# Value tiles' PSUM copies at the head of ScalarE's rounds, and the second head pair's query projection at steps 1 to 4 of the first pair

**Profile.** The page is one execution under the profiler, slowest core; times in us unless marked ns, Lnnn a source line. Parts: engine busy times, 40 slices in busy tenths (PEclk is TensorE's granted clock), DMA queues, the critical chain, the costliest instruction groups (busy, mean ns, idle before and its releaser), DMA issues. The chain is left out here.

```text
span 2191.5 us, 27695 instructions
## 1 busy us (share of the span) xinstructions
PE 2123.9 (97%) x10640; PEld 1748.4 (80%) x10640; DVE 1162.9 (53%) x1317; ACT 877.7 (40%) x1386; POOL 785.9 (36%) x639
## 2 busy tenths in 40 slices
PE   7999999999998989999999999999999999999996
PEld 7888888888887777778778787778888888888885
DVE  7744444458685255553356543154954444447787
ACT  6433333335453544442322343334533333335444
POOL 2664656475461000000231100001274646547364
PEclk9999999999999999999999999999999999999998
DMA  4332333387453011112232341042142323339545
GB/s 144 96 135 96 123 109 115 114 282 224 143 175 107 10 32 31 30 30 68 68 97 78 125 154 48 10 135 87 46 138 96 135 96 115 116 130 331 178 125 173
DMA packets 138309, 249.06 MB, mean 114 GB/s; under 512 B 11393, under 2 KB 76946, under 8 KB 132546
## 3 DMA queue, kind: packets, MB, share of 16 engines
q1 hardware_dynamic: 138178, 247.29, 34.5%
HBM read 182.18 MB, written 62.98 MB: 112 GB/s over the span
## 5 line engine op out<-in xcount | busy, mean ns | idle before, releaser
L1717 PE MATMUL ps<-xc,wg 128*128 128x512 f32 x1176 | 457.7, 389 | 2.7 <-issue 2.7
L1718 PE MATMUL ps<-xc,wg 128*128 128x512 f32 x1176 | 457.5, 389 | 0.0
L1719 PE MATMUL ps<-xc,wg 128*128 128x512 f32 x1176 | 457.5, 389 | 0.0
L2361 DVE TENSOR_TENSOR d_op<-d_raw,d_op 128x1024 fp32r<-128x1024 f32 (+1 forms) x154 | 221.3, 1468 | 111.8 <-ACT d_op L1198 111.1
L1717 PEld LDWEIGHTS ps<-xc,wg 128*128 128x128 f32 x1176 | 220.8, 188 | 49.2 <-issue 3.5
L1719 PEld LDWEIGHTS ps<-xc,wg 128*128 128x128 f32 x1176 | 220.8, 188 | 46.0
L1718 PEld LDWEIGHTS ps<-xc,wg 128*128 128x128 f32 x1176 | 220.8, 188 | 45.5
L1728 PE MATMUL ps<-d_op 128*128 128x512 f32 x616 | 240.2, 390 | 0.7 <-DVE d_op L2361 0.7
L1729 PE MATMUL ps<-d_op 128*128 128x512 f32 x616 | 239.7, 389 | 0.0
L1730 PE MATMUL ps<-d_op 128*128 128x512 f32 x616 | 239.7, 389 | 0.0
L1198 ACT ACTIVATE d_op<-d_raw 128x1024 fp32r<-128x1024 f32 (+1 forms) x154 | 140.5, 936 | 188.9 <-DMA d_raw<-in_w_ff_down 65.4
(11 more groups left out here) (324 smaller groups left out, 4062.2 us busy)
## 6 DMA issues: line engine op xcount, KB each, us to landing
w_raw<-in_w_ff_gate SPq DMA_DIRECT2D x22, 1024.0 KB, 6.7
w_raw<-in_w_ff_up SPq DMA_DIRECT2D x22, 1024.0 KB, 5.2
hid_dram<-hid SPq DMA_DIRECT2D x22, 1024.0 KB, 4.6
sums_dram<-h_sums SPq DMA_DIRECT2D x22, 1024.0 KB, 3.9
d_raw<-in_w_ff_down SPq DMA_DIRECT2D x88, 256.0 KB, 5.3
d_raw<-sums_dram SPq DMA_DIRECT2D x88, 256.0 KB, 3.5
d_raw<-hid_dram SPq DMA_DIRECT2D x66, 256.0 KB, 4.9
raw<-in_w_mix_in SPq DMA_DIRECT2D x24, 512.0 KB, 4.0
```

The source lines that it names most:

```text
L1717: mm(acc, hi, x_hi, start=STARTS[q] and k == 0, stop=False, skip_group_check=True)
L1718: mm(acc, hi, x_lo, start=False, stop=False, skip_group_check=True)
L1719: last = mm(acc, lo, x_hi, start=False, stop=k == 3, skip_group_check=True)
L2361: op = ve.tensor_tensor(lo, src, f32(hi), ALU.subtract)
```

**Starting point.**

| what | value |
| --- | --- |
| time, median of 3 runs | 2194.84 us (2192.85 to 2196.35) |
| profiled execution: time, span | 2193.26 us, 2191.5 us |
| TensorE matmuls busy | 2123.9 us (97% of the span) |
| VectorE busy | 1162.9 us (53%) |
| ScalarE busy | 877.7 us (40%) |
| GpSimd busy | 785.9 us (36%) |
| TensorE clock granted, mean | 0.995 of full speed |
| TensorE busy from 800 to 850 us | 47.77 us of 50 |

**Reference program.**

```python
y = swiglu(rms_norm(x, g_ff1_pre), w_ff1_gate, w_ff1_up, w_ff1_down)
x = x + 0.5 * rms_norm(y, g_ff1_post)
y = hybrid_mixer(rms_norm(x, g_mix_pre), w_mix_in, ...)      # the change acts here
x = x + rms_norm(y, g_mix_post)
...

def hybrid_mixer(h, w_in, ...):
    z = h @ w_in
    fq, fk, fv = ...                       # 8 heads of 64 each, columns of z
    log_f = log_sigmoid(z[..., OFF_FF:OFF_GQ] + b_f)
    o_fox = head_rms_norm(forgetting_attention(fq, fk, fv, log_f), g_fox_out)
    ...

def forgetting_attention(q, k, v, log_f):  # causal, by blocks of 128 queries
    c = cumsum(log_f)
    for i in range(S // 128):
        s = q_i @ k[:L].T * dh ** -0.5 + c_i - c[:L]
        o_i = softmax(where(causal, s, -inf)) @ v[:L]
```

**Modification.** ScalarE copies a value tile out of PSUM at the head of its round and not at its end. In the first pair the 24 products of the second pair's query projection go from steps 7 to 11 (5, 5, 5, 5 and 4) to steps 1 to 4 (6 each); the last 6 products of the first pair's own key projection go from step 1 to step 0, before the first scores; and the split of the second pair's query weights goes from steps 3 (ScalarE) and 4 (VectorE) to just ahead of the first step. The other pairs keep their order.

```diff
@@ ScalarE, ff_2
                 for s in range(NT + 3):
+                    if f == 0 and s >= 8:
+                        keep_v(s - 8)
                     if s < NT:
                         square1(bd, s)
...
                         high_h(bd, s - 3)
-                    if f == 0 and s >= 8:
-                        keep_v(s - 8)
@@ ScalarE, attend_fox
-                if p < PAIRS and a in (3, 6):
+                if p < PAIRS and a in ((3, 6) if p else (6,)):
                     high_s(S_Q + 2 * p + (2 if a == 3 else 3))
@@ ScalarE, ahead of the steps
             exponents(1)
+            high_s(S_Q + 2)
             for g in range(FOX_N + 4):
                 attend_fox(g)
@@ TensorE, project_next
-                if 7 <= a < 12:
+                if p == 0 and 1 <= a < 5:
+                    project(nxt, 0, 7, 6 * (a - 1), 6 * a)
+                if p > 0 and 7 <= a < 12:
                     project(nxt, 0, 7, 5 * (a - 7), min(5 * (a - 6), 24))
...
                 if p == 0 and a == 0:
-                    project(here + 1, 1, 1, 6, 18)
-                if p == 0 and a == 1:
-                    project(here + 1, 1, 1, 18)
+                    project(here + 1, 1, 1, 6)
@@ VectorE, attend_fox
-                if p < PAIRS and a in (4, 7):
+                if p < PAIRS and a in ((4, 7) if p else (7,)):
                     low_s(S_Q + 2 * p + (2 if a == 4 else 3))
@@ VectorE, ahead of the steps
             keep_decay(1)
+            low_s(S_Q + 2)
             for g in range(FOX_N + 4):
                 attend_fox(g)
```

**Effect.** The kernel now needs 0.53% less time.

| | before | with the change |
| --- | --- | --- |
| median, runs beside each other | 2195.6 us (4 runs) | 2181.76 us (4 runs, 2179.8 to 2182.43) |
| the same, timed again later | 2193.34 us (11 runs) | 2182.44 us (5 runs) |
| ratio to before, 95% interval | | 0.9947, 0.9935 to 0.9959 |
| profiled execution: time, span | 2193.26 us, 2191.5 us | 2182.21 us, 2180.5 us |
| TensorE matmuls busy | 2123.9 us | 2120.3 us |

The ratio is a gain of 0.53%, or 11.6 us of 2195.6, with an interval of 9.0 to 14.3 us; the later timing gave 0.9948 (0.9935 to 0.9960). The forecast was a gain of 9.3 us and a time of 2185.5 us, with 2182.5 as the low end of its range.

The account below looks back on a forecast made before the run. TensorE was taken to bound the kernel, so time is gained only where it waits: 7.6 us at the value tiles plus about 1.7 us net in the first pair, together 9.3 us, giving 2185.5 us, range 2182.5 to 2190.0.

Parts of the forecast that it names:

- both places: Where TensorE waits: at the value tiles for ScalarE's copies, and in the first pair; 7.6 us and net about 1.7 us.
- shares of 7.6 and 1.7 us: Predicted gains: 7.6 us at the value tiles, about 1.7 us net in the first pair, together 9.3 us.
- way to slower: Steps 7 to 11 lose 5.5 us, TensorE's clock drops for as much, value tiles wait anew for rows: about 2200 us.
- 6.0 us of waits: Value tiles: TensorE waits three times for ScalarE's copies, 6.0 us in all, expected to go.
- 1.6 us of slow products: Value tile 2 after the long wait: 7.19 us against tile 3's 5.56 us; these 1.6 us should go too.
- The 7.6 us that the sum had for the value tiles: Value tiles: waits for ScalarE's copies, 6.0 us, and slow products after the long wait, 1.6 us, both gone.
- the rows for the turns follow early enough: Value tiles: rows that the turns need come early enough for no new wait, by the author's reading; no size given.
- 1.4 us in the wait for the transfer: First pair: six more projection products before the first scores fill 1.4 of the 1.9 us wait for row sums' DMA.
- 1.5 us in steps 2 to 4: First pair: eighteen products (4.1 us) go where TensorE waits 2.6 us, mostly for VectorE's probability copies; 1.5 us counted.
- 1.2 us lost in steps 7 to 11: First pair: 24 products (5.5 us of filling) leave; waits for exponentials and copies can reopen, 1.2 us counted lost.

**Why the prediction was right, and where its sum was short.**

**The main cause.** The gain comes from the value tiles. TensorE waited for ScalarE's copies of the finished tiles, and the copies stood at the end of ScalarE's rounds. With the copies alone moved to the heads of the rounds, TensorE's way from the first value product to the first gate product took 58.24 us, against 66.56 us before and 58.21 us with the whole change: 8.3 us, and a gain in time of 7.5 us (4.8 to 10.3). With the first pair's new order alone the kernel gained 2.2 us (0.2 to 4.4) and that way took 66.48 us. The forecast named both places and the direction, and its shares of 7.6 and 1.7 us came out as 8.35 and 2.31 us in the trace. Both were short, and the sum had no term for the clock in the first pair, which its way to slower alone speaks of.

**The wait and the half clock behind it.** The prediction took 6.0 us of waits and 1.6 us of slow products behind the longest. With only the first copy moved, the tile behind the long wait began 0.79 us after the turn ahead of it, ran 5.54 us instead of 7.19, and the way shortened by 66.56 - 61.42 = 5.1 us, of which about 3.6 are the wait and about 1.6 the slow products. In the three executions with the wait of 3.3 us the clock was at half behind it (0.50 to 0.56 granted over 3.5 us, and 7.19, 7.11 and 8.20 us for the tile), in the five without it was not (5.54 us). The waits of 1.3 us left the clock alone in all executions that have them. The Trainium skill says the same of waits in "TensorE: Matmul & The Clock Gate", section "HAM oscillation — how this bites in real kernels": a wait that is long enough drops TensorE's clock, and the work behind it begins slowly. The rows here agree: half the clock after 3.3 us, none lost after 1.3 us.

**The term that was too small.** The 7.6 us that the sum had for the value tiles measured 8.35 us. The wait list counts idle time from the modelled end of the products ahead, 1.03 us after the last turn's start, while the next product would have started 0.79 us after it. From start to start, the gaps ahead of the three tiles were 4.36, 2.36 and 2.36 us before and 0.79 us after: 6.7 us and not 6.0.

**No new wait for the rows.** The prediction assumed that the rows for the turns follow early enough. They do: with the change, the three tiles that waited before start 0.78 to 0.79 us after the turns ahead of them, and the only waits for rows in this stretch are those of before (2.3 us in all, ahead of the first value tile).

**The first pair.** The prediction counted 1.4 us in the wait for the transfer, 1.5 us in steps 2 to 4, and 1.2 us lost in steps 7 to 11: 1.7 us net. It measured 2.31 us. Eighteen products more, 18 x 0.227 = 4.1 us of work, lengthened the way from the first scores to the first turn back (TensorE's transpose of finished attention rows, step 5) by 14.49 - 12.14 = 2.35 us, so 1.75 us ran in waits; the rest of the pair shortened by 50.37 - 45.71 = 4.66 us where 24 x 0.227 = 5.45 us of products left it, so 0.8 us came back as waits. With the six products in the transfer's wait, 1.4 us, this is the whole. The prediction gave no working for its 1.5 and 1.2 us; that they missed by only 0.25 and 0.4 us is in part luck. That first term is only worth something together with the second: with the key products alone moved, a wait of 1.11 us for the first exponential opened, and the values of step 4 came 0.1 us earlier.

**The way to slower** that the prediction named, that steps 7 to 11 lose all 5.5 us of filling as waits, the clock drops and the value tiles wait anew, did not come: of 5.45 us 0.8 came back, the clock granted was 1.00 through these steps, and no value tile waited anew for rows.

**What stays open.** The two parts explain 8.35 + 2.31 = 10.7 us, which lies inside the measured 9.0 to 14.3 us; whether there is more, these intervals do not show. What there may be more of is the clock in the first pair. In five profiled executions with the query products left in steps 7 to 11, the pair took longer by 4.0, 1.6, 1.5 and 0.3 us in four, with the clock down among its first steps, and in one it held; in three with them in steps 1 to 4 it held each time. With the rest of the change in place and the query products left late the kernel took 2187.86 us and not 2182.44, 5.4 us more, where the pair's own way in the profiled executions was 2.5 us longer; and the clock granted over the whole kernel was 0.991 to 0.994 in those seven runs, against 0.995 or 0.996 in the five of the whole change. So it is likely that the filling keeps the clock. But part of that loss can lie elsewhere: 2.2 us of the difference between the two profiled executions lay at the gate products, in code that both share. How often the clock falls in either order, and behind which wait, stays open: with the first copy alone moved, the first scores behind the 1.92 us wait for the transfer already ran slowly (0.60 granted from 767 to 770 us), while the same wait left the clock at 1.00 before the change.

**What to carry to other kernels.**

Ask of each copy out of PSUM what stands ahead of it on its engine: a copy whose tile is long done should not stand behind work that waits for another engine, and a long wait on TensorE costs more than its length when the clock falls with it (3.6 us of wait brought 1.6 us of slow products, once 2.7). Read such gains from start to start and not from listed idle times, where ends are modelled. Filling products were worth most here in the steps whose transposes or values wait for the other engines' chain; take them from steps whose own work covers that chain, and move the pieces together, since a piece that fills one wait can open the next.

**What was not expected.**

The same code ahead of the change and behind it takes different times from execution to execution, in steps that look like the clock. The 32 small gate products and what follows up to the forget rows' transposes took 14.87, 16.48 or 18.06 us (within 0.01 us) in eight executions, whatever the kernel. Stretches of the first profile with the change, at these products:

```profile
723.00:728.00 5.00, 5.00 (x35) 4.42 (x34) 0.00 (x0) 4.46 (x5) 0.00 (x0) 0.82 0.00 0
728.00:733.00 5.00, 5.00 (x13) 3.94 (x13) 2.44 (x2) 4.95 (x8) 0.00 (x0) 0.50 0.00 0
733.00:737.00 4.00, 4.00 (x19) 3.29 (x18) 0.00 (x0) 3.97 (x6) 0.00 (x0) 1.00 0.49 131
```

TensorE has no wait here, the products come one behind the other, and still the granted clock (the third number from the end) falls to half; the gate products use 17 of 128 rows. In these rows a busy engine was thus no guard of its clock; whether the few rows are the reason, no run here shows. When the fall is short or absent, the projection behind runs at 0.23 us a product from the start; in the two executions with 14.87 us, 0.9 us of the gain went into a new wait for VectorE's tile `la`.

At the very start, the first products of the feed-forward followed each other at 0.21 us in six executions, for some 7 to 19 products, and at 0.12 us almost from the first in two (256 columns), though the granted clock reads 1.00 in the profile of before, which is of the six, and in the one with the change, which is of the two; the turn behind them came at 25.23 us in the profile of before and 23.49 us with the change, and between 23.46 and 25.36 us in all eight. The Trainium skill, on the page "TensorE: Matmul & The Clock Gate", part 1, says that the number of slow products at the start differs from run to run for the same kernel; the rows agree, the code being the same; the clock's record here does not show the difference. The start moves a span by up to 1.9 us, the gate products and what follows up to the first scores by up to 2.3 us, so two single profiles can't be subtracted as a whole: the parts have to be cut and compared one by one.
